# A modulation row applied in two steps: the scale in place as x lands, the shift by quarters of the columns

### What is the reference?

```python
mod = (silu(c) @ w_ada + b_ada).reshape(-1, 9, 1024)
hh = _rms(x, g_norm[0]) * (1 + mod[:, 1]) + mod[:, 0]   # row 1: scale, row 0: shift
x = x + 0.5 * mod[:, 2] * _rms(_swiglu(hh, w_ffn1_in, w_ffn1_out), g_norm[1])
```

### Which lines change?

The scale row is applied to a chunk in place in float32 (`xa`), as soon as RA and the chunk's 1/rms are there. The shift row is made in quarters of 256 columns (`ada0(q)`), and each quarter is added to the four first chunks, into xn and t1; TensorE transposes that quarter (`Tq`) and ScalarE copies it to hT, before the next quarter. The first `hid` waits for a quarter of hT at each pair of its eight steps in k, not for whole chunks. Chunk 4 is scaled ahead of the last quarter. On SyncE chunks 0 to 3 are asked for at once, 4 to 7 when the second shift weight has landed, 8 to 11 when w1 block 3 has. The small modulation product `ada(1)` now stands right behind the scale row, and so its four weight buffers come free there; `ada(0)` stands behind the last quarter.

```diff
         on("sq", 0, c)
-    on("ada0")
-    on("pre", 0, 0)
+    on("ada1")
     for c in range(4):
-        on("pre", 0, c + 1)
-        on("T", 0, c)
-        if c < 2:
-            on("ada", c)
-        on("sq", 0, c + 4)
+        on("xa", 0, c)
+    on("ada", 1)
+    for q in range(4):
+        on("ada0", q)
+        if q == 3:
+            on("sq", 0, 4)
+            on("ada", 0)
+        on("Tq", q)
+        if q == 2:
+            on("xa", 0, 4)
+    on("add", 0, 4)
+    for r in range(2):
+        on("adab", r)
+    for c in range(5, 8):
+        on("sq", 0, c)
     for i, (j, t) in enumerate([(j, 0) for j in range(4)] + [(j, t) for j in range(8) for t in range(2) if j > 3 or t]):
         if i < 3:
-            on("pre", 0, i + 5)
+            on("xa", 0, i + 5)
+            on("add", 0, i + 5)
         elif 11 <= i < 15:
-            on("pre", 0, i - 3)
+            on("xa", 0, i - 3)
+            on("add", 0, i - 3)
         on("hid", 0, j, t)
...
+        def xe_(c_):
+            return xn[:, c_, :] if c_ < 2 else t1[:].bitcast(BF16)[:, (c_ - 2) * 1024:(c_ - 1) * 1024]
+
         def late_(r):
...
                     w = W(wname)
-                    for x in m.need("pe", *before, ("w", wname), *ready):
+                    for x in m.need("pe", *before, ("w", wname), *(ready(k) if callable(ready) else ready)):
                         pe.wait_ge(*x)
...
-            def ada0():
-
-                for r in (1, 0):
-                    b, before = banks.take2(("mod_ps", r), ("mod_read", r))
-                    for q in range(4):
-                        nm = ("ada", r, q)
-                        w = W(nm)
-                        out = ps[:, b + q // 2, (q % 2) * 256:(q % 2) * 256 + 256]
-                        for k in range(8):
-                            for x in m.need("pe", *before, ("w", nm), ("cT128",)):
-                                pe.wait_ge(*x)
-                            mm(out, cT128[:, k, :], w[:, k * 256:(k + 1) * 256], k == 0, k == 7, *([("mod_ps", r, q // 2)] if k == 7 and q % 2 else []))
+            def mod_quarter(r, q, out, before, *names):
+                nm = ("ada", r, q)
+                w = W(nm)
+                for k in range(8):
+                    for x in m.need("pe", *before, ("w", nm), ("cT128",)):
+                        pe.wait_ge(*x)
+                    mm(out, cT128[:, k, :], w[:, k * 256:(k + 1) * 256], k == 0, k == 7, *(names if k == 7 else []))
+
+            def ada1():
+                b, before = banks.take2(("mod_ps", 1), ("mod_read", 1))
+                for q in range(4):
+                    mod_quarter(1, q, ps[:, b + q // 2, (q % 2) * 256:(q % 2) * 256 + 256], before, *([("mod_ps", 1, q // 2)] if q % 2 else []))
+
+            def ada0(q):
+
+                b, before = banks.take(("mod_ps", 0, q), ("RBq", q))
+                mod_quarter(0, q, ps[:, b, 0:256], before, ("mod_ps", 0, q))
+
+            def Tq(q):
+                banks.i += q == 3
+                for i, cs in enumerate(((0, 1), (2, 3)) if q == 3 else ((0, 1, 2, 3),)):
+                    b, before = banks.take(("Tq_ps", q, i), ("hTq", q))
+                    out = ps[:, b, :].bitcast(BF16)
+                    for c_ in cs:
+                        for kk in range(2):
+                            k, o_ = 2 * q + kk, (kk * len(cs) + c_ - cs[0]) * 128
+                            for w in m.need("pe", *before, ("xe", q, c_ // 2), ("identB",)):
+                                pe.wait_ge(*w)
+                            ins = pe.transpose(out=out[:, o_:o_ + 128], in_=xe_(c_)[:, k * 128:(k + 1) * 128], identity=identB[:])
+                    ins.then_inc(*m.up("pe_sum", ("Tq_ps", q, i), *([("T_ps", 0, c_) for c_ in range(4)] if i else [])))
+                banks.i += q == 3
             def ada(r):
-                b, before = banks.take(("ada_ps", r), ("adar", r)) if r not in (3, 4, 8) else banks.give(7, 1, ("ada_ps", r), ("adar", r))
+                b, before = banks.take(("ada_ps", r), ("adar", r)) if r not in (0, 3, 4, 8) else banks.give(7, 1, ("ada_ps", r), ("adar", r))
                 for k in range(8):
...
                 rhs = lambda k: hT[:, k, t * 512:(t + 1) * 512]
-                ready = [("hT", L, 4 * t + i) for i in range(4)]
+                ready = [("hT", L, 4 * t + i) for i in range(4)] if L or t else lambda k: [("hTq", k // 2)]
                 early = L == 2 and j < 4
...
+            def Tq(q):
+                n = 256 if q == 3 else 512
+                for i in range(512 // n):
+                    src = ps[:, banks.at(("Tq_ps", q, i)), :].bitcast(BF16)[:, 0:2 * n].rearrange("p (k t) -> p k t", t=n)
+                    for w in m.need("act", ("Tq_ps", q, i)):
+                        a.wait_ge(*w)
+                    ins = a.activation(out=hT[:, 2 * q:2 * q + 2, n * i:n * i + n], in_=src, func=AF.Copy)
+                ins.then_inc(*m.up("act_tile", ("hTq", q), *([("hT", 0, c_) for c_ in range(4)] if q == 3 else [])))
+
             def T(L, cidx):
...
                     v.tensor_tensor(out=RA[:, hs], in0=RA[:, hs], in1=t1[:, hs], op=ALU.add).then_inc(*m.up("dve_tile", ("RA", 0, 0)))
-                for half in range(2):
-                    hs = slice(half * 512, (half + 1) * 512)
-                    for w in m.need("dve", ("mod_ps", 0, half), ("RB0",)):
+
+            def ada0(q):
+                qs = slice(q * 256, (q + 1) * 256)
+                for w in m.need("dve", ("mod_ps", 0, q), ("RB0",), ("RA", 0, 0)):
+                    v.wait_ge(*w)
+                src = ps[:, banks.at(("mod_ps", 0, q)), 0:256]
+                v.tensor_tensor(out=RB[:, qs], in0=RB[:, qs], in1=src, op=ALU.add).then_inc(*m.up("dve_tile", ("RBq", q), *([("RB", 0, 0)] if q == 3 else [])))
+                for c_ in range(4):
+                    for w in m.need("dve", ("RBq", q), ("xa", 0, c_)):
                         v.wait_ge(*w)
-                    v.tensor_tensor(out=RB[:, hs], in0=RB[:, hs], in1=ps[:, banks.at(("mod_ps", 0)) + half, :], op=ALU.add).then_inc(*m.up("dve_tile", *([("RB", 0, 0), ("mod_read", 0)] if half else [])))
-                t1_by[0] = ("RA", 0, 0)
+                    ins = v.tensor_tensor(out=xe_(c_)[:, qs], in0=xst[:, c_, qs], in1=RB[:, qs], op=ALU.add)
+                    if c_ % 2:
+                        ins.then_inc(*m.up("dve_tile", ("xe", q, c_ // 2), *([("xn", 0, c_ - 1), ("xn", 0, c_)] if q == 3 else [])))
+                t1_by[0] = ("T_ps", 0, 3)
...
+            def xa(L, cidx):
+                x = xst[:, cidx, :]
+                for w in m.need("dve", ("pre_rstd", L, cidx), ("RA", L, cidx // 8)):
+                    v.wait_ge(*w)
+                v.scalar_tensor_tensor(out=x, in0=x, scalar=rst[:, cidx:cidx + 1], in1=RA_(L, cidx)[:], op0=ALU.mult, op1=ALU.mult).then_inc(*m.up("dve_tile", ("xa", L, cidx)))
+
+            def add(L, cidx):
+                for w in m.need("dve", ("xa", L, cidx), ("RB", L, cidx // 8), ("T_ps", 0, cidx - 2)):
+                    v.wait_ge(*w)
+                v.tensor_tensor(out=xn[:, cidx % 2, :], in0=xst[:, cidx, :], in1=RB_(L, cidx)[:], op=ALU.add).then_inc(*m.up("dve_tile", ("xn", L, cidx)))
+
             def pre(L, cidx):
                 n = L * 12 + cidx
-                x = xst[:, cidx, :] if L == 0 else xb[:, (n - 12) % 4, :]
+                x = xb[:, (n - 12) % 4, :]
                 for w in m.need("dve", ("pre_rstd", L, cidx), ("RA", L, cidx // 8), ("RB", L, cidx // 8), t1_by[0]):
...
                 v.scalar_tensor_tensor(out=t1[:], in0=x, scalar=rst[:, n:n + 1], in1=RA_(L, cidx)[:], op0=ALU.mult, op1=ALU.mult).then_inc(*m.up("dve_tile", ("xa", L, cidx)))
-                prev = [("T_ps",) + divmod(n - 2, 12)] if n >= 2 else []
+                prev = [("T_ps",) + divmod(n - 2, 12)]
                 if L == 2 and cidx in (0, 1, 8, 9):
...
                 s.dma_start(out=small[:, O_A:O_P127], in_=small_d[:, O_A:O_P127]).then_inc(*m.up("ld_tab", ("ld_tab",), step=16))
                 s.dma_start(out=bsp_b, in_=rows_d[:, R_BSP:R_BSP + 512].partition_broadcast(128)).then_inc(*m.up("ld_bsp", ("ld_bsp",), step=16))
-                load_xst(0)
+                for i in range(4):
+                    load_xst(i)
                 for w in m.need("sp", ("quad0",)):
                     s.wait_ge(*w)
                 for q in range(4):
                     s.dma_start(out=quad[32 * q:32 * q + 2].rearrange("p r e -> p (r e)"), in_=quad_d[q]).then_inc(*m.up("ld_quad", ("ld_quad",), step=16))
-                for w in m.need("sp", ("w", ("ada", 1, 3))):
-                    s.wait_ge(*w)
-                for i in range(1, 4):
-                    load_xst(i)
-                for w in m.need("sp", ("w", ("ada", 0, 0))):
+                for w in m.need("sp", ("w", ("ada", 0, 1))):
                     s.wait_ge(*w)
                 for i in range(4, 8):
...
```

(10 more changed lines are left out.)

### What did one profiled run look like?

How to read it: one execution, slowest core, us unless ns; L and a number is a source line. 1 busy time by engine, 2 the same in 40 slices (tenths; PEclk the granted TensorE clock), 3 DMA queues, 4 the chain that set the end, 5 groups by cost and what they waited for, 6 DMA issues and landing times.

```text
span 1274.1 us, 19048 instructions; the slowest of 8 cores (1265.9 to 1274.1 us)
## 1 busy us (share of the span) xinstructions
PE 1184.8 (93%) x6521; PEld 597.6 (47%) x6521; DVE 690.1 (54%) x1156; ACT 434.0 (34%) x720; POOL 228.6 (18%) x395
## 2 busy tenths in 40 slices
PE   5499999999999989898999997998999999999997
PEld 2244456664444445544444443454444445664443
DVE  3535467773544869847543386456544446772232
ACT  3233145551323436632211254352223314551111
POOL 2310211001113024322110143232112010000000
PEclk9589999999999989999999998999999999999999
DMA  8991699345249570336979469866994392832232
GB/s 146 226 202 33 109 166 204 54 67 158 99 123 190 167 149 34 68 66 118 172 134 157 94 186 174 159 111 119 169 165 128 88 150 50 150 52 75 105 116 100
DMA packets 45060, 160.33 MB, mean 126 GB/s; under 512 B 5811, under 2 KB 6011, under 8 KB 44958
## 3 DMA queue, kind: packets, MB, share of 16 engines
q0 software_dynamic: 27312, 97.66, 46.5%
q1 hardware_dynamic: 15926, 55.16, 14.1%
q10 hardware_dynamic: 1728, 6.29, 1.3%
HBM read 231.51 MB, written 25.24 MB: 202 GB/s over the span
## 4 chain that ended last, share of the span: by engine, by line
PE 81%; DVE 6%; DMA 4%; ACT 3%; issue 2%; POOL 2%; ACTq 0%; DVEq 0%; POOLq 0%; SPq 0%
PE ps L549 80%; DMA sb_U<-x_in 2%; DMA sb_W<-w_all 2%; PE ps L631 1%; DVE sb_Sb L1275 1%; DVE sb_bn L1342 1%; ACT sb_xn L992 1%; DVE sb_bn L1312 1%; POOL sb_rst L1432 0%; ACT sb_xn L1014 0%; DVE sb_t L1128 0%; PE ps L757 0%; ACT sb_U L970 0%; DVE sb_U L1356 0%; ACT sb_U L975 0%
## 5 line engine op out<-in xcount | busy, mean ns | idle before, releaser
L549 PE MATMUL ps<-sb_hT,sb_W 128*128 128x512 bf16 (+1 forms) x2088 | 445.1, 367 | 7.3 <-ACT sb_hT L898 4.5
L549 PEld LDWEIGHTS ps<-sb_hT,sb_W 128*128 128x128 bf16 x2088 | 203.2, 98 | 218.2 <-issue 17.2
L549 PE MATMUL ps<-sb_W,sb_U 128*128 128x512 bf16 (+1 forms) x1312 | 286.7, 380 | 15.5 <-DMA sb_W<-w_all 14.3
L549 PEld LDWEIGHTS ps<-sb_W,sb_U 128*128 128x128 bf16 x1312 | 130.0, 100 | 165.3 <-issue 18.1
L1421 POOL DMA_DIRECT2D sb_W<-w_all x186 | 100.0, 549 | 559.8 <-PE ps L549 542.6
L549 PE MATMUL ps<-sb_W,sb_hT 128*128 128x512 bf16 x768 | 176.3, 386 | 11.6 <-DVE sb_U L1167 4.2
L1153 DVE SCALAR_TENSOR_TENSOR sb_t<-ps,sb_rst,sb_RG 128x1024 f32<-128x1024 f32 x35 | 44.9, 1284 | 144.5 <-POOL sb_rst L1432 143.7
L549 PEld LDWEIGHTS ps<-sb_W,sb_hT 128*128 128x128 bf16 x768 | 74.8, 99 | 101.2 <-issue 19.3
L549 PE MATMUL ps<-sb_U,sb_W 128*128 128x512 bf16 (+1 forms) x484 | 107.1, 368 | 1.0 <-DVE sb_W L1364 1.0
L912 ACT ACTIVATE sb_junk<-ps 128x1024 bf16<-128x1024 f32 x35 | 35.9, 1025 | 194.9 <-PE ps L549 194.9
L1167 DVE TENSOR_TENSOR sb_U<-sb_tmp,ps 128x512 bf16<-128x512 f32 x57 | 39.0, 686 | 96.9 <-PE ps L549 77.7
(11 more groups left out here) (187 smaller groups left out, 1278.8 us busy)
## 6 DMA issues: line engine op xcount, KB each, us to landing
sb_W<-w_all POOLq DMA_DIRECT2D x186, 512.0 KB, 12.8
xs<-sb_xb SPq DMA_DIRECT2D x24, 512.0 KB, 3.3
sb_xb<-xs SPq DMA_DIRECT2D x24, 512.0 KB, 4.3
sb_U<-x_in SPq DMA_DIRECT2D x12, 512.0 KB, 22.9
sb_xb<-x_in SPq DMA_DIRECT2D x12, 512.0 KB, 6.1
y_out<-sb_xb SPq DMA_DIRECT2D x11, 512.0 KB, 2.9
sb_RG<-rows_s SPq DMA_DIRECT2D x7, 512.0 KB, 6.2
st_out<-sb_Sb ACTq DMA_DIRECT2D x6, 512.0 KB, 8.3
```

What stands on the lines that cost most here:

```text
L549: ins = pe.matmul(out, lhsT=lhsT, rhs=rhs, start=start, stop=stop, skip_group_check=again)
```

### How long did it take before?

| what | value |
|---|---|
| timed runs, median | 1275.09 us |
| profiled execution, its own time | 1275.63 us |
| its span, slowest core (of 1265.9 to 1274.1) | 1274.1 us |
| PE busy | 1184.8 us (93%) |
| DVE busy | 690.1 us (54%) |
| ACT busy | 434.0 us (34%) |
| POOL busy | 228.6 us (18%) |
| weight blocks, issue to landing | x186, 512 KB each, median 12.8 us |
| x chunks, issue to landing | x12, 512 KB each, median 22.9 us |

### Did it help?

Change in run time: +0.17%.

The changed kernel is slightly slower: 1277.66 us (median of 20 runs) beside 1275.38 us for the kernel before in 20 runs on the same chip, a ratio of 1.0017 with a 95% interval of 1.001 to 1.0023, or some 2.2 us. The profiled execution took 1277.62 us.

A forecast was written before the change was run, and what follows sets the result against it. The prediction took the start to be bound by transfers, with DMA engines full at 225 GB/s. The first hidden product at 56 to 58 us, some 8 us sooner, with the gain lasting, gave 1267 us, range 1261 to 1274.

The forecast's parts named there:

- The expected gain: Start of the kernel: the first hidden product starts at 56 to 58 us, some 8 us sooner than 64.98.
- only about 5 us of work: Behind the last shift weight: products 1.87 us, a row add and four adds about 1.6, a transpose and copy.
- The prediction's sum: First hidden product at 56 to 58 us, by the last shift weight near 51 or chunk 4 scaled near 54.
- the last shift weight land at 51 us: Start transfers: up to two more x chunks ahead, some 4 us at 225 GB/s, land it near 51, not 46.8.
- Chunk 4 on VectorE: Before the last quarter: chunk 4, asked for near 38 us, is squared near 51 and scaled near 54.
- The prediction's strongest case for a slower kernel: Start: early x delays modulation weights, chunk 4 holds VectorE; first product about 70 us, time 1280; chance of slower 0.08.
- a gain at the start would last to the end: After the start: PE full and DMA empty from 100 to 120 us, so no transfer takes the gain back.

### Why was the prediction wrong?

The prediction was 1267 us, 8 us faster; the kernel became 2.2 us slower. The main cause is TensorE's order at the start: each quarter of the shift row took 4.50 us or more there and not 1.9, and that spent the gain. A PSUM bank still held at the end of the hidden stage made most of the 2.2 us. And a wait for x further on limits what a sooner start is worth. With the order and the bank both put right the kernel took 1273.3 us beside 1276.2 before the change on the same chip, so 1267 us was not reached that way either.

**The expected gain was made and then spent in the start, by TensorE's order.** The prediction said that behind the last block of shift weights stand only about 5 us of work: its product, the additions, a transpose and a copy. That step failed. In the program each quarter's product stands behind the transposes of the quarter before, and those wait for VectorE, which waits for the product: each round takes 4.50 us instead of the 1.9 us of VectorE's own work. Nothing in this can start before chunk 3 is scaled. So the weights had long landed: with all four products put first, the last was multiplied at 45.77 us, the moment it landed, while the changed kernel came to it at 57.51. That one edit in TensorE's order started the first hidden product 6.0 us sooner (mean of four cores) and the kernel took 1273 to 1274 us, beside 1274.1 for one run of the kernel before on that chip. The prediction's sum, which had the first hidden product at 56 to 58 us, lacked two rounds that are 2.6 us too long each, and the full wait for chunk 4. It also had the last shift weight land at 51 us, since more chunks of x would come ahead of it; that was mis-sized too (45.8 with the products first), but it was not on the path.

**Chunk 4 on VectorE was seen, but sized 8 us too small.** VectorE scales chunk 4 ahead of the last quarter. The prediction had it squared near 51 us and scaled near 54; it was squared at 58.73 and its scaling ended at 62.35, since ScalarE takes the square only behind the copy of the third quarter, which hangs on the rounds. This made the last round 7.24 us. With the products first and chunk 4 also moved behind the last quarter, the first hidden product started another 5.0 us sooner. The prediction's strongest case for a slower kernel named this wait, but with modulation weights that come late, and it was the weights that were early.

**The sooner requests for x did bring time.** Chunk 3 was squared at 42.49 us and not 48.08. With the old requests for chunks 0 to 7 put back into the changed kernel it took 1282 to 1283 us.

**That a gain at the start would last to the end held only for part of it.** The prediction read full TensorE and empty DMA engines from 100 to 120 us as proof that no transfer takes it back. With the products first and chunk 4 out of the way as well, the first hidden product started at 53.08 us in the mean of four cores, 11 us sooner than in the changed kernel and 8.6 us sooner than before the change. The hidden stage still ended no sooner than with the products first alone (153.18 and 153.13 us), only 2.3 us sooner than before the change (155.43): chunks 6 and 7 landed for their squares at 61.7 and 66.6 us, ahead of ScalarE's first Silu in its order. The empty stretch says nothing of the 40 us before it, when the DMA share is 1.04 (60 to 80 us) and 0.87 (80 to 100). In the changed kernel the stretches that the prediction went by read as before:

```profile
45.00:50.00 5.00, 2.46 (x15) 1.79 (x16) 2.88 (x6) 1.02 (x1) 1.90 (x4) 0.50 1.03 225
...
100.00:120.00 20.00, 20.00 (x128) 9.45 (x126) 11.55 (x13) 7.49 (x13) 2.35 (x6) 1.00 0.00 1
```

(The columns are the stretch, its length, busy time of PE, PE's weight loads, VectorE, ScalarE and GpSimd, the granted clock, DMA share and GB/s.)

**That it became slower, not just no faster, comes mostly from a PSUM bank.** No step of the prediction looked at this. TensorE leaves its products in eight PSUM banks, which the kernel hands out in turn, as a ring. Each new step takes banks from it, and the change leaves the ring four banks further on at the first hidden product (at 24, not 20). The products behind the hidden stage use fixed banks, the first of them bank 0, which the last hidden product now holds: TensorE waits 1.11 us for VectorE there, and the way from the second hidden product to the first product of sums became 1.27 us longer on every core (89.07 against 87.80). With the ring moved on by four more, an edit of one line, the wait was gone and the kernel took 1276.29 us beside 1276.21 before the change (0.9998, interval 0.9988 to 1.0009). By the trace this is 1.27 of the 2.2 us; the difference of the two ratios, 0.19%, is larger, but the intervals allow 1.27 us. The two traces also differ outside this stage, in the mean of eight cores: the first hidden product starts 1.7 us later (63.67 and 61.96), and the way from the first product of sums to the end takes 1115.6 us and not 1114.4, in part at a lower granted clock near 415 us (last section). These are single executions, and the slowest core alone sets the time, so such parts need not sum to the 2.2 us; how much of it they are is open.

The page "Perfetto Trace Analysis" of the Trainium skill advises, under "Optimizing Tensor Performance", to rotate independent groups of matmuls through different PSUM banks so that the evacuation of one overlaps the next. This trace agrees, seen from the other side: where the next product takes the bank just written, TensorE stood for 1.11 us.

### What carries over to other kernels?

Work cut into pieces can lose its gain to the order on one engine: where an engine both starts and ends a piece, put the next piece's first step ahead of this piece's last, or, as here, the pieces run one round trip after another. When a prologue takes another number of PSUM banks from a ring, look where the ring meets fixed banks later on. Where a start is bound by transfers, the gain can end, as here, at the landing of the next thing that an engine in order will ask for; look for it before the gain is counted.

### What was not expected of the hardware?

Asking sooner brought little while the DMA engines were full (a share of 1.02 from 25 to 60 us): on core 1 chunks 1 to 3 were asked for at 6 to 9 us and not from 26 us on, and chunk 3 was squared only 5.6 us sooner. Weight blocks and chunks came in turn, each kind every 4.6 to 5.6 us: with the shift products put first, chunks were squared as they landed at 33.90, 38.47 and 43.17 us, and weight blocks multiplied as they landed at 35.58, 40.17 and 45.77. The page "DMA: Bandwidth & Descriptors" of the Trainium skill says under "Queues, rings and completion order" that each DMA engine takes its queues in turn, packet by packet; the two series agree with that.

The granted clock of TensorE moved the work without any edit to it. In the rounds of the changed kernel (46 to 64 us) it is 0.50 on core 1, the lower of its two levels (1.2 and 2.4 GHz), and a quarter's product takes 1.91 us; with the old requests for x the last quarter's product fell, on core 5, into a stretch at 0.97 and took 1.04. Near 415 us TensorE waits 2.58 us for VectorE in both kernels, and on some cores the clock then falls to the lower level. Core 1 before the change, and changed:

```profile
413.99 3.61 PE L549 MATMUL ps<-sb_W,sb_hT 128*128 128x512 bf16 x16 [2.58 <-DVE sb_t L1153]
416.02 5.30 PE L563 MATMUL ps<-sb_W,sb_hT 128*128 128x512 bf16 x16 [2.58 <-DVE sb_t L1214]
```

The same 16 products take 5.30 us and not 3.61 (granted clock from 405 to 422 us: 0.90, and 1.00 before). It fell there on seven of the eight cores of the changed kernel, on two before the change, on one with the ring moved alone and on seven with the products first and the ring moved. So the ring does not decide it; no run shows what does.
